# Where the conditioning chunks of a two-block transformer kernel are made

**Profile.** One profiled execution on the slowest core, in us unless ns is written; L12 is line 12 of the kernel. 1 busy time (PEld: TensorE's weight loads), 2 busy tenths in 40 slices (PEclk: granted clock), 3 DMA queues, 4 the chain that ended last, 5 costly groups with the idle time before them and its releaser, 6 DMA issues.

```text
span 3214.9 us, 39706 instructions
## 1 busy us (share of the span) xinstructions
PE 2915.2 (91%) x15118; PEld 2329.1 (72%) x15118; DVE 2459.4 (77%) x3409; ACT 1230.5 (38%) x1885; POOL 714.9 (22%) x744
## 2 busy tenths in 40 slices
PE   7999999899999998999999999999999996756663
PEld 3677787777879997798999999888888885222221
DVE  2489996757878887588644655898989996988886
ACT  3332224444244345445535454444444442111111
POOL 0001100001310100051000000222222225777773
PEclk9999999999999999999999999999999998888877
DMA  9655673536859794377444544999999999999997
GB/s 392 262 209 195 253 287 128 197 118 249 314 217 339 285 369 170 150 283 268 155 148 145 184 171 159 415 413 416 403 417 405 414 396 367 390 409 409 409 410 311
DMA packets 164173, 934.87 MB, mean 291 GB/s; under 512 B 23824, under 2 KB 44560, under 8 KB 56720
## 3 DMA queue, kind: packets, MB, share of 16 engines
q0 software_dynamic: 75264, 503.46, 39.9%
q1 hardware_dynamic: 74896, 405.80, 32.4%
q10 hardware_dynamic: 13824, 23.07, 1.9%
HBM read 902.89 MB, written 29.37 MB: 290 GB/s over the span
## 4 chain that ended last, share of the span: by engine, by line
PE 65%; DVE 16%; DMA 8%; issue 4%; POOL 4%; ACT 2%; DVEq 0%; ACTq 0%; POOLq 0%; SPq 0%
PE psum L1310 32%; PE psum L1209 17%; DMA memh<-dots,memr 4%; DVE psum L2690 3%; DVE w_lo L1632 3%; PE psum L1507 3%; DVE junk L2166 2%; PE psum L1526 2%; PE psum L1260 2%; POOL memr L1077 2%; POOL memh L1065 1%; PE psum L1274 1%; DMA memr<-in_peer_v_dram,memr 1%; PE psum L1241 1%; PE psum L1448 1%
## 5 line engine op out<-in xcount | busy, mean ns | idle before, releaser
L1632 DVE TENSOR_TENSOR w_lo<-memr,w_hi 128x1024 fp32r<-128x1024 f32 x642 | 782.0, 1242 | 309.6 <-ACT w_hi L1625 309.0
L1625 ACT ACTIVATE w_hi<-memr 128x1024 fp32r<-128x1024 f32 x642 | 671.8, 1057 | 869.6 <-PE psum L1310 331.1
L1310 PE MATMUL psum<-h_hi,w_hi 128*128 128x512 f32 (+1 forms) x1600 | 558.0, 349 | 7.7 <-DVE w_lo L1632 7.2
L1310 PE MATMUL psum<-h_hi,w_lo 128*128 128x512 f32 (+1 forms) x1600 | 547.9, 342 | 0.0
L1310 PE MATMUL psum<-h_lo,w_hi 128*128 128x512 f32 (+1 forms) x1600 | 547.8, 342 | 0.0
L2166 DVE CUSTOM_DVE_ANT_0 junk<-memr 128x2048 bf16<-128x2048 f32 x208 | 486.9, 2341 | 38.0 <-DMA memr<-in_ada_dram 36.0
L1209 PE MATMUL psum<-w_hi,l_hi 128*128 128x512 f32 x1024 | 399.1, 390 | 3.9 <-DVE w_lo L1632 3.1
L1209 PE MATMUL psum<-w_hi,l_lo 128*128 128x512 f32 x1024 | 398.4, 389 | 0.0
L1209 PE MATMUL psum<-w_lo,l_hi 128*128 128x512 f32 x1024 | 398.4, 389 | 0.0
L1553 PE MATMUL psum<-memr,memh 128*128 128x512 f32 x448 | 246.0, 708 | 147.0 <-ACT memh L2085 118.3
L1044 POOL DMA_DIRECT2D memr<-in_ada_dram x160 | 86.6, 542 | 1188.8 <-DVE mod L2169 1060.6
(11 more groups left out here) (335 smaller groups left out, 4684.2 us busy)
## 6 DMA issues: line engine op xcount, KB each, us to landing
memr<-in_panels_dram SPq DMA_DIRECT2D x341, 1024.0 KB, 7.5
memr<-in_ada_dram POOLq DMA_DIRECT2D x160, 1024.0 KB, 5.2
dots<-sq ACTq DMA_DIRECT2D x64, 256.0 KB, 9.8
memh<-in_panels_dram SPq DMA_DIRECT2D x10, 1024.0 KB, 13.5
memr<-in_xin_dram SPq DMA_DIRECT2D x4, 1024.0 KB, 8.6
memr<-in_panels_dram SPq DMA_DIRECT2D x8, 512.0 KB, 16.1
gstore<-sq ACTq DMA_DIRECT2D x16, 256.0 KB, 2.8
memh<-gstore SPq DMA_DIRECT2D x2, 2048.0 KB, 8.0
```

The source lines that it names most:

```text
L1310: ins = pe.matmul(bank(o["bank"])[:, 0:o["w"]], w_[:, c, :], x_[:, kc, :], start=kc == 0 and j == 0, stop=kc == DC - 1 and j == 2)
L1625: act.activation(hi, a, ACT.Copy).then_inc(hi_ready, 1)
L1632: dve.tensor_tensor(lo_, a, hi.bitcast(F32), ALU.subtract).then_inc(lo_ready, 1)
```

**Old kernel.**

| what | before |
|---|---|
| median of 3 runs | 3216.72 us (3214.74 to 3217.26) |
| the profiled execution: its time, its span | 3216.67 us, 3214.9 us |
| TensorE busy | 2915.2 us (91%) |
| VectorE busy | 2459.4 us (77%) |
| the chunks' multiply and sum on VectorE, x208 | 486.9 us, 2341 ns each, the last at 1458.3 us |
| chunk loads, GpSimd queue, x160 | 1024 KB each, median 5.2 us from issue to landing |
| panel loads, SyncE queue, x341 | 1024 KB each, median 7.5 us |

**Computes.**

```python
for l in range(DEPTH):                       # first block, two layers, context and latent tokens
    shift, scale, gate = jnp.split(sc @ w_ada[l] + b_ada[l], 3, axis=-1)
    ...
    x = x + gate[:, None] * merge_groups(o_a, lat_a[3], o_b, lat_b[3], w_out[l])
...
for l in range(DEPTH_2):                     # second block, one layer
    mod = sc @ w_ada[l] + b_ada[l]           # 2048 -> 6 x 2048
    sh1, sc1, ga1, sh2, sc2, ga2 = jnp.split(mod, N_ADA, axis=-1)
    h = _rmsnorm(x, g_mix[l]) * (1.0 + sc1[:, None, :]) + sh1[:, None, :]
    mix = _hybrid_mixer(h, ...)
    x = x + ga1[:, None, :] * mix
    h = _rmsnorm(x, g_ffn[l]) * (1.0 + sc2[:, None, :]) + sh2[:, None, :]
    x = x + ga2[:, None, :] * _peer(h, ...)
return _rmsnorm(x, g_final)
```

**Modification.** Of the 160 chunks, the last 48 (the second block's second shift, scale and gate) are made within the second block: 24 in its 42 input projections, 8 in its 16 out projections, 16 in its 16 query projections. For these there is one load place, and the product is written over the chunk itself instead of into `junk`. The other 112 are spread anew over the first block: 42 (46 before) in the first layer's input projections, 3 (14) in its up projections, 19 (32) in its out projections, 32 (46), 4 (9) and 12 (13) in the second layer's. The second block's panels go through four places instead of six, since one chunk place and one vector stay taken. The vector is loaded and prepared one stage later, and the gates are stored after the keys.

```diff
 N_ADA = sum(ADA)
+ADA_FIRST = N_ADA - 2 * DC - 3 * DC
...
         ring_at = [RING, RING + PANEL, ADAR, ADAR + PANEL, CACT, CACT + PANEL]
+        SECOND = (5, 0, 3, 1)
         dense_at = [RING, RING + PANEL, AR + 6144, CACT + D]
...
         cond_before = [[k for k in range(n) if cond_slot[k] == cond_slot[n]] for n in range(COND)]
-        slot_of = [None] * COND + [i % SLOTS if i < first_2 else (i - first_2 + SLOTS) % len(ring_at) for i in range(COND, first_u)]
+        slot_of = [None] * COND + [i % SLOTS if i < first_2 else SECOND[(i - first_2) % len(SECOND)] for i in range(COND, first_u)]
         for j in range(QUAD):
...
-        spread(COND, 46, [0] * 5 + [1.1] * 12 + [1.4] * 18 + [0] * 2)
-        spread(COND + 37, 14, [1] * 6 + [0])
-        spread(COND + 44, 32, [1] * 14 + [0] * 2)
-        for j, n in enumerate([2] * 5 + [1] * 12 + [2] * 4 + [1] * 16):
+        spread(COND, 42, [0] * 5 + [1.2] * 12 + [1.35] * 18 + [0] * 2)
+        spread(COND + 37, 3, [0] * 3 + [1] * 3 + [0])
+        spread(COND + 44, 19, [1] * 14 + [0] * 2)
+        for j, n in enumerate([0] * 3 + [1] * 25 + [0] + [1] * 7 + [0]):
             ada_after[COND + 60 + j] = n
-        spread(COND + 97, 9, [1] * 6 + [0])
-        spread(COND + 104, N_ADA - 2 * DC - 147, [1] * 13 + [0] * 3)
+        spread(COND + 97, 4, [0] * 3 + [1] * 3 + [0])
+        spread(COND + 104, ADA_FIRST - 100, [1] * 13 + [0] * 3)
+        for j, n in enumerate([0] + [1, 0] * 4 + [0, 1, 0, 1] + [0, 1, 0] + [1, 1, 0] * 6 + [1] * 5 + [0] * 3):
+            ada_after[first_2 + j] = n
+        spread(first_2 + 42, 8, [1] * 14 + [0] * 2)
+        spread(first_2 + 58, 16, [1] * 16)
...
                 begun["next"], st["quad"], st["ahead"] = st, QUAD, 2 * QUAD
+            if layer == 1:
+                st["post"] = "c2"
             g += 37
...
-            if layer == 0:
-                stage("load_c2", engines=("sp",))
-
             def mla_kq(h, q=q, kn=kn, qr=qr, kr=kr):
...
             summed = gemm(g, DC, out_proj)
-            if layer == 0:
-                summed["post"] = "c2"
             first = summed["outs"][0]["half"]
...
                     o["gained"] = ("final_g", out_chunk(o["n"] - summed["outs"][0]["n"]))
-            stage("store_x", x=X, gate=layer == DEPTH - 1, engines=("sp",))
+            stage("store_x", x=X, engines=("sp",))
+            if layer == 0:
+                stage("load_c2", engines=("sp",))
...
         keys["choose"], keys["upto"] = 0, queries["k"]
+        stage("store_gate", engines=("sp",))
         g += 1
...
+        def ada_place(n):
+
+            return (n % 2, n // 2) if n < ADA_FIRST else (0, ADA_FIRST // 2 + n - ADA_FIRST)
+
         def half_freed(eng, m):
...
                     if i >= first_2:
-                        sp.wait_ge(ada_used, N_ADA - 2 * DC)
+                        sp.wait_ge(ada_used, ADA_FIRST)
                     elif slot_of[i] == SPARE:
...
                     nout += 1
-                    if st["gate"]:
-                        a = ADA0[2] + 5 * DC
-                        with nc.allow_non_contiguous_dma(reason="one column of the gates becomes a row"):
-                            sp.dma_start(gate2_d.rearrange("o (c p) -> p (o c)", p=P),
-                                         mod[:, a:a + DC, LAT:LAT + 1].rearrange("p a b -> p (a b)")).then_inc(gate2_out, 16)
+                elif st["kind"] == "store_gate":
+                    sp.wait_ge(ada_used, N_ADA - 2 * DC)
+                    a = ADA0[2] + 5 * DC
+                    with nc.allow_non_contiguous_dma(reason="one column of the gates becomes a row"):
+                        sp.dma_start(gate2_d.rearrange("o (c p) -> p (o c)", p=P),
+                                     mod[:, a:a + DC, LAT:LAT + 1].rearrange("p a b -> p (a b)")).then_inc(gate2_out, 16)
                 elif st["kind"] == "load_gain":
...
                     gs = [o["g"] for o in st["outs"] if o["g"] is not None]
-                    ahead = len(ring_at) if max(gs, default=0) + 1 >= first_2 else SLOTS
+                    ahead = len(SECOND) if max(gs, default=0) + 1 >= first_2 else SLOTS
                     upto = min(max(gs) + 1 + ahead, first_u + SLOTS) if gs else nxt
...
             for n in range(N_ADA - 2 * DC):
-                o = first_chunk.get(n - 2)
+                lag = 2 if n < ADA_FIRST else 1
+                o = first_chunk.get(n - lag)
                 while o is not None and added < len(adds) and adds[added][1]["n"] <= o["n"]:
...
                 if n >= 2:
-                    pool.wait_ge(ada_used, n - 1)
-                pool.dma_start(adar[:, n % 2, :], ada[n]).then_inc(ada_in[n % 2], 16)
+                    pool.wait_ge(ada_used, n - lag + 1)
+                slot, _ = ada_place(n)
+                pool.dma_start(adar[:, slot, :], ada[n]).then_inc(ada_in[slot], 16)
             for st, _, p_ in adds[added:]:
...
                     act.preload_act_table_set("natural_log_exp_and_others")
-                if st.get("post") == "c2" and p_ == 1:
+                if st.get("post") == "c2" and p_ == 2:
                     act.wait_ge(c2_in, 16)
...
                 dve.wait_ge(cvec_ready, 1 + (a == ADA0[2]))
-            dve.wait_ge(ada_in[n % 2], 16 * (n // 2 + 1))
-            w = adar[:, n % 2, :]
+            slot, turn = ada_place(n)
+            dve.wait_ge(ada_in[slot], 16 * (turn + 1))
+            w = adar[:, slot, :]
...
             for v_, m in ((0, CTX), (1, LAT)) if both else ((1 if a < ADA0[2] else 0, LAT),):
-                chain(dve.tensor_tensor_reduce(junk[:, :], w, cact[:, v_, :], 1.0, 0.0, ALU.mult, ALU.add,
+                chain(dve.tensor_tensor_reduce(junk[:, :] if n < ADA_FIRST else w, w, cact[:, v_, :], 1.0, 0.0, ALU.mult, ALU.add,
                                                mod[:, a, m:m + 1]))
...
                     dve_gated(dve, p_ - LY0 - 1)
+                for j in range(o["ada"]):
+                    ada_chunk(dve, o["ada0"] + j, chain)
                 if p_ == LY0 + 6:
```

**Forecast.** It took TensorE to bound the first block and expected the second to pay through VectorE's single chunk place. Sum: 3216.7 - 15 + 26 + 5 = 3233 us; forecast 3232 us, range 3205 to 3250.

**After the run.** Change in run time: +1.2%.

The changed kernel takes 3251.15 us (median of 4 runs, 3249.31 to 3261.72) against 3215.73 us for the kernel before in the same rounds. The ratio is 1.0121, 95% interval 1.0095 to 1.0146. It was measured again later beside other runs: 3257.97 against 3217.05 us, ratio 1.0124, 1.0107 to 1.0140.

What follows compares the result with a forecast made beforehand.

Steps and rivals of the forecast that it cites:

- the cycle of load and multiply: Second block: with one place the next load starts after the last chunk is used, 8.0 us per chunk against 5.9 per panel.
- what is hidden: Query projections: low halves made about two panels ahead hide about 8 us of 16 x 2.1 = 34, leaving 26 us lost.
- The input projections: Second block's input projections: two chunks per three panels nearly fit, five in a row at the end do not; 5 us lost.
- The first block: First block: most of TensorE's 8.6 us and 7.2 us waits go, with knock-on at the seams; 15 us gained.
- Four places instead of six: Second block's panels: four places hold enough panels, so no cost was counted.
- The out projections: Second block's out projections: 8 chunks in 16 are free.
- The other side: Second block: chunk loads land in about 3 us, the cycle fits a panel, first block's gain remains, 3203 us; faster 0.20.

**Why the prediction was wrong.**

The forecast was 3232 us with a range of 3205 to 3250; the kernel took 3251.15. The direction, the places of gain and loss, and the cycle of load and multiply were right. The sizes were not: what was to be hidden in the query projections was not, and in the input projections and the first block the terms were too small, with errors that partly cancel.

**The main cause.** In the query projections each chunk has one load place, so load and multiply follow each other: 5.05 us to land, 2.29 us to multiply, 0.55 us between, 7.9 us per chunk, while a panel takes 5.8 us of matmuls. VectorE makes the low halves of the weights behind these chunks, and the stage, from the first query matmul to the first key matmul, grew from 99.2 to 146.2 us. With the multiplies kept and the 16 loads left out it took 103.8 us. With two load places, and all of the work, it took 108.8 us, and the kernel took 3220.17 us against 3219.54 before: the loss of 1.2% was gone (ratio 1.0003).

**The step that failed: what is hidden.** For the query projections I took 16 x 2.1 = 34 us of overrun and let the two panels that VectorE makes ahead hide 8 us of it, for 26 us. The stage grew by 47 us. The cycle (8.0 us forecast, 7.9 measured) was right. But a lead hides a delay only if the stage can end before the slow chain does, and this one cannot: VectorE copies the transposes out after its last chunk, and TensorE waited 8.5 us for that. The stage is as long as VectorE's chain. Its parts, by the starts of the chunks:

- 14.9 us from the first query matmul to the first chunk (1875.0 to 1889.9), since VectorE first finishes the norm's parts and two low halves. The forecast left this out, though the trace before has it: there VectorE ends the low half behind the norm's parts 15 us after the first query matmul.
- 12.5 us to the second chunk, whose load took 9.6 us beside the panels that were then loaded, where the later ones took 5.0 to 5.2.
- 12 turns of 7.9 us to the fourteenth.
- 12.6 us to the fifteenth, behind the low half of a panel that came late.
- 7.9 us to the last, and 3.3 us for its multiply and the first copy.

That is 14.9 + 12.5 + 12.6 + 13 x 7.9 + 3.3 = 146 us, less 99.2 is 47 us, not 26. Had I asked when the last chunk ends, the sum would have been 14.9 + 15 x 8.0 + 3.3 - 99.2 = 39 us, with the 3.3 us taken from the later trace. The two long turns, 4.6 and 4.7 us over, make up the rest.

**The late panel.** In the changed kernel a panel of the dense product is loaded only when the last query panel gives up its place, and its low half stands ahead of the last two chunks in VectorE's order; VectorE idled 7.8 us for it. With the 16 loads left out it idled 5.9 us there, and the stage was 4.6 us longer than before, with TensorE waiting 5.0 us at the end. With four panel places alone it idled 5.9 us too, but no chunk stood behind, and the stage took 99.2 us. So the 4.6 us that are left without the loads seem to come from the places and the order of the chunks together. No run has six places with the chunks, or the chunks ahead of that half, so this is read from the traces and not shown.

**The input projections: 5 us forecast, 13 to 18 measured.** I asked only whether the load cycle fits between panels. The loads account for the smaller part: with all 48 loads left out and the multiplies kept, the stretch still takes 325.0 us against 314.1 without the chunks, and 327.0 to 332.2 with both. The multiplies themselves stand in front of softmax steps; TensorE's idle time before the transposes rose from 4.9 to 20.6 us with the multiplies alone. A busy share of 57% for VectorE (148.89 of 260 us) did not show that.

**The first block: 15 us forecast, 26 to 29 measured.** I counted the two waits on VectorE that the profile names, 8.6 us for the squares' sums in the up projections and 7.2 us for low halves. The first vanished, the second only fell to 4.3 us. By the marks of the traces 8.8 us came by the end of the first layer's input projections, 8.4 us over its up projections (by the next load of gates), and 10 us over the second layer's up projections. What made the rest was not isolated. The busy times show one part: the same 7528 matmuls of the first block took 1406.9 us before and 1397.3 after, so 9.6 of the 26.4 us are less busy time for the same matmuls and 16.8 are less idle time. Over the second layer's up projections, for one, the granted clock was 0.91 before (1207 to 1280 us) and 0.97 after (1188 to 1250 us). My term counted waits only.

**Four places instead of six: right by themselves.** With that alone the kernel took 3218.28 us against 3219.54, ratio 0.9996. What they may cost with the chunks is said above.

**The out projections: forecast free.** They took 2.5 us more than before in the first profile of the changed kernel and nothing more in the second (from their long run of matmuls to the first query matmul: 94.1 and 91.6 us, 91.6 before).

**The sum by measured terms,** from the two profiles of the changed kernel: -26 to -28 for the first block, +13 to +18 for the input projections, +52 for the out and query projections with the keys, +36 to +45 in all, where the two timed comparisons gave 35 and 41 us. So the first block gained 11 to 13 us more than forecast, and the losses were 8 to 13 us and 26 us larger; of the 26 us the query stage has 21. That the forecast still came within 19 us of the time is in part luck: the larger gain covered some of the larger losses. (Its other side, the gain alone, is 3216.7 - 15 = 3202 us; the forecast has 3203.)

**The other side,** loads that land in 3 us so that the cycle fits a panel, was not met: the fastest of the chunk loads in the second block landed in 4.9 us. The Trainium skill, page "DMA: Bandwidth & Descriptors", section "Anatomy of one DMA — SWDGE (gpsimd) path", gives 2.0 us plus the bytes over 436 GB/s; for 1 MiB that is an estimate of 4.4 us. The traces show 5.05 us here, 0.6 more. By either figure a load and a multiply in turn are longer than a panel's 5.8 us.

**What to carry to other kernels.**

Before moving work to a place where an engine has room, write down its cycle with the buffers that it will have there: with one load place, load and use add up. Here chunks that are 2.6 us of work gave VectorE a turn of 7.9 us, of which it sat idle 3.1. The Trainium skill, page "Trainium Kernel Development and Optimization", section "Best Practices", says to double-buffer so that transfers and compute overlap; the run with two places agrees, 108.8 us for the stage against 146.2. Then ask what in the stage stands behind the last item: if the stage cannot end before it, the stage is as long as the time to the first item, the turns, and what follows the last item, and panels made ahead hide none of that. Last, look at what else stands between the items in that engine's order: here one low half that came late cost 4.7 us of the chain.

**What the runs showed of the hardware.**

- Loads of 1 MB on the GpSimd queue landed in 5.0 to 5.2 us with one of them under way at a time and, behind ten of these twelve, a panel load issued 0.9 us later (1905 to 1999 us of the changed kernel), in 9.6 us when several panel loads were under way at once (1892.7 us), and in a median of 8.8 us when two of them were under way beside the panels. The stage then moved 290 GB/s instead of 223, with a DMA share of 0.76 instead of 0.58: each load took longer, and the stage was shorter.
- The waits cost clock as well. In the query stage the granted clock averaged 0.89 (1.00 before), and the 64 key matmuls right after TensorE's 8.5 us wait came at a mean of 0.77:

```profile
2021.20:2031.00 9.80, 9.49 (x64) 9.33 (x64) 0.77 0.32 24
```

  Within that row the clock is 0.50 (1.2 GHz) from 2021.2 to 2025.0 us and 1.00 (2.4 GHz) from 2027 us on. Before, without such a wait, these matmuls took 7.5 us at 1.00, so the wait cost 2.3 us more behind it. With the loads left out they took 10.0 us at 0.70 behind a wait of 5.0 us. The Trainium skill, page "TensorE: Matmul & The Clock Gate", section "What's actually happening", has two levels, 1.2 and 2.4 GHz, set by how busy TensorE has been; the rows agree, with the low level behind the wait and the high one after it.
- Writing the product over the chunk as fp32 cost VectorE the same as writing bf16 to `junk`: 2286 ns median for both.
